# The head of a hybrid MLA and Mamba-2 layer: another way to the root mean square of x, another order of the first loads and splits

### Which function is being tuned?

```python
mod = silu(c) @ w_ada + b_ada        # six vectors of 1024: shift1, scale1, gate1, ...
h   = rms_norm(x, g_pre_mix) * (1.0 + scale1) + shift1
q_lat, kv_lat, k_rope, z, xbc, dt_raw, gate_a, gate_b = split_cols(h @ w_in, IN_SIZES)
attn = mla_attention(q_lat, kv_lat, k_rope, positions, ...) @ w_o_attn
ssm  = mamba2_mixer(z, xbc, dt_raw, ...) @ w_o_ssm
merged = sigmoid(gate_a) * attn + sigmoid(gate_b) * ssm
x = x + gate1 * rms_norm(merged @ w_out, g_post_mix)
h2 = rms_norm(x, g_pre_mlp) * (1.0 + scale2) + shift2
x = x + gate2 * rms_norm(relu(h2 @ w_ff1) ** 2 @ w_ff2, g_post_mlp)

def rms_norm(x, g):
    return x * lax.rsqrt(jnp.mean(x * x, axis=-1, keepdims=True) + EPS) * g
def rope_tables(positions):          # inv = ROPE_THETA ** (-arange(32) / 32)
    ang = positions[..., None] * inv
    return jnp.cos(ang), jnp.sin(ang)
```

### What was edited?

- The sum of squares of x: before, TensorE added the eight squared chunks with 8 matmuls of 512 columns against a matrix of ones, ScalarE took the root of 128x512 and VectorE its reciprocal. After, VectorE adds the eight squared chunks (7 additions of 128x512), TensorE reduces them with 4 matmuls of one column, VectorE scales (128x4), GpSimd raises to the power -0.5 (128x4), TensorE spreads the result with 4 matmuls (step `rep_x`) and ScalarE copies it to `x_inv`.
- The loads: before, x, then `vec`, then the weight units. After, the first two units of W_ada, `vec` (which now also holds the identity, the positions and the frequencies), x, then the other units. The load of `time` is gone.
- The splits of the first weights: units 0 and 1 are split ahead of the spreading of the root, and the others, two at a time, in the odd steps `mod c` (before: in the even ones). `hlo` of chunk c stands between the two `modulate` calls (before: behind them, `x_normed` and the splits).
- The rotary angles and their sine and cosine: before, at the very start; after, a step `ang` in front of the fifth convolution block. Step `kd` moves behind the first block. `AHEAD = 4` equals `RING - 1`, which stood there.

```diff
@@ -61,6 +61,7 @@
 
 RAW = 14
 RING = 5
+AHEAD = 4
 UNIT = 1024
 CB = 512
@@ -146,7 +146,7 @@
 
 
 def steps():
-    order = [("crep",), ("rmsx",)]
+    order = [("crep",), ("rmsx",), ("rep_x",)]
     for c in range(KC):
         order += [("mod", c), ("kb", c)]
     order += [("kv",)]
@@ -154,8 +154,8 @@
     fill = sum([pieces(name, n) for name in ("z", "ga", "gb", "oa") for n in range(GEMMS[name])], [])
     adas = [("ada", m) for m in range(2 * KC, MODS)]
     ql = [("mm", "ql", 0, 0, 2), ("ev", "ql", 0)]
-    before = {0: [("pre",) + BLOCKS[HEAD], ("kd",)], 1: [("pre",) + BLOCKS[HEAD + 1]], 2: [("cc", 0), ("dts",)],
-              3: [("cc_t", 0), ("fold", "ql", 0)], 4: [("dt_sum",), ("seg",)], 5: [("kr",), ("lat",)], 6: [("lat_t",)],
+    before = {0: [("pre",) + BLOCKS[HEAD]], 1: [("kd",), ("pre",) + BLOCKS[HEAD + 1]], 2: [("cc", 0), ("dts",)],
+              3: [("cc_t", 0), ("fold", "ql", 0)], 4: [("dt_sum",), ("seg",), ("ang",)], 5: [("kr",), ("lat",)], 6: [("lat_t",)],
               7: [("uq",)], 8: [("uq_t",)], 9: [("uk",), ("qr_t",)], 10: [("kr_t",)], 11: [("sc",)], 12: [("cc", 1)], 13: [("cc_t", 1)]}
     before |= {14 + kb: [("turn_p", kb)] for kb in range(TB)} | {18: [("pv",)], 19: [("uv",)]}
     behind = {1: [("kvs",)], 2: ql + [("dt_own",)], 4: [("qrms",), ("cc_s", 0)], 5: [("qrep",)], 14: [("cc_s", 1)]}
@@ -272,7 +272,7 @@
     _n = split_of(_s)
     _last = _last if _n is None else _n
 
-    _to = min(_last + RING - (C_UNITS if _s[0] == "cc" else 1), len(SPLITS) - 1)
+    _to = min(_last + min(AHEAD, RING - (C_UNITS if _s[0] == "cc" else 1)), len(SPLITS) - 1)
 
 
     while _to >= 0 and any(STREAM[_u][3] and UNIT_STEP[_u] + LAND_STEPS > _i
@@ -633,10 +629,11 @@
 
     @block.sync
     def _(sp):
-        for q in range(4):
-            sp.dma_start(xt[:, 2 * q:2 * q + 2, :], a["xt"][:, 2 * q:2 * q + 2, :]).then_inc(x_in[q], 16)
-        sp.dma_start(vec[:, :], a["vec"]).then_inc(S["vec_in"], 16)
         for u, (what, n, part, plain) in enumerate(STREAM):
+            if u == 2:
+                sp.dma_start(vec[:, :], a["vec"]).then_inc(S["vec_in"], 16)
+                for q in range(4):
+                    sp.dma_start(xt[:, 2 * q:2 * q + 2, :], a["xt"][:, 2 * q:2 * q + 2, :]).then_inc(x_in[q], 16)
             if u == RAW - 2:
                 sp.dma_start(row[:, :], a["row"]).then_inc(S["row_in"], 16)
                 sp.dma_start(con[:, :], a["con"]).then_inc(S["con_in"], 16)
@@ -686,9 +683,16 @@
                       .then_inc(S["a_done"], 1)
             elif kind == "rmsx":
                 out = free_a(pe, step)
-                for c in range(KC):
-                    pe.wait_ge(S["sq_x"], c + 1)
-                    ins = pe.matmul(out[:, :], ones[:, :], x_sq[c], start=c == 0, stop=c == KC - 1)
+                pe.wait_ge(S["x_sum"], KC - 1)
+                for tb in range(TB):
+                    ins = pe.matmul(out[:, tb:tb + 1], x_sq[0][:, tb * P:(tb + 1) * P], ones[:, 0:1], start=True, stop=True)
+                ins.then_inc(S["a_done"], 1)
+            elif kind == "rep_x":
+                out = free_a(pe, step)
+                pe.wait_ge(S["rstd_x"], 1)
+                for tb in range(TB):
+                    ins = pe.matmul(out[:, tb * P:(tb + 1) * P], lat_rstd[:, tb:tb + 1].broadcast_to([P, P]), ident,
+                                    start=True, stop=True)
                 ins.then_inc(S["a_done"], 1)
             elif kind in ("qrep", "yrep", "rrep"):
                 out = free_a(pe, step)
@@ -969,20 +973,14 @@
                 split[0] += 1
 
         act.dma_start(c_row, a["c"]).then_inc(S["c_in"], 16)
-        act.dma_start(time[:, :], a["time"]).then_inc(S["time_in"], 16)
         for n in range(2):
             ps, free = a_ready(act, ("crep",), n)
             act.activation(silu_c[:, n * CB:(n + 1) * CB], ps[:, :], ACT.Silu).then_inc(free, 1)
         for c in range(KC):
             act.wait_ge(x_in[c // 2], 16)
             act.activation(x_sq[c], xt[:, c, :], ACT.Square).then_inc(S["sq_x"], 1)
-        act.wait_ge(S["half_set"], 4)
-        act.activation(root_of[:, :], eps_col[:, :], ACT.Sqrt)
-        ps, free = a_ready(act, ("rmsx",))
-        act.activation(x_inv, ps[:, :], ACT.Sqrt, scale=1.0 / D, bias=eps_col[:, 0:1]).then_inc(free, 1)
-        act.wait_ge(S["trig"], 1)
-        act.activation(sin[:, :, :], sin[:, :, :], ACT.Sin).then_inc(S["trig_act"], 1)
-        act.activation(cos[:, :, :], cos[:, :, :], ACT.Sin).then_inc(S["trig_act"], 1)
+        hi_of(act, 0)
+        hi_of(act, 1)
         for at, step in enumerate(ORDER):
             kind = step[0]
             if kind == "mod":
@@ -991,9 +989,9 @@
                 act.wait_ge(S["g_set"], c + 1)
                 act.activation(xt[:, c, :], xt[:, c, :], ACT.Identity, scale=g_mix[:, c:c + 1], bias=mod[:, c:c + 1])\
                    .then_inc(S["h_f"], 1)
-                if c % KV_ROWS == 0:
-                    hi_of(act, c)
+                if c % KV_ROWS and c + 1 < KC:
                     hi_of(act, c + 1)
+                    hi_of(act, c + 2)
                 act.wait_ge(S["h_edge"], c + 1)
                 act.activation(hhi[:, c, :], xt[:, c, :], ACT.Copy).then_inc(S["h_hi"], 1)
                 act.activation(h_own[:, c, :], xt[:, c, PREV:WIN], ACT.Copy).then_inc(S["h_own"], 1)
@@ -1041,6 +1039,13 @@
                 taken(act, ("cc_t", step[1]))
                 part = ct[:, step[1] * C_GROUPS:(step[1] + 1) * C_GROUPS, :]
                 act.activation(part, part, ACT.Silu).then_inc(S["ct_v"], 1)
+            elif kind == "rep_x":
+                ps, free = a_ready(act, step)
+                act.activation(x_inv, ps[:, :], ACT.Copy).then_inc(free, 1)
+            elif kind == "ang":
+                act.wait_ge(S["trig"], 1)
+                act.activation(sin[:, :, :], sin[:, :, :], ACT.Sin).then_inc(S["trig_act"], 1)
+                act.activation(cos[:, :, :], cos[:, :, :], ACT.Sin).then_inc(S["trig_act"], 1)
             elif kind == "kv":
                 act.wait_ge(S["kv_done"], 1)
@@ -1180,24 +1185,26 @@
                                      ALU.add, ALU.mult).then_inc(S["g_set"], 1)
 
         def x_normed(c):
+            if c == 0:
+                taken(dve, ("rep_x",))
             dve.tensor_tensor(xt[:, c, :], xt[:, c, :], x_inv, ALU.mult).then_inc(S["x_n"], 1)
 
-        dve.wait_ge(S["time_in"], 16)
...
@@ -1213,8 +1220,16 @@
                 gain(0)
                 continue
             if kind == "rmsx":
-                taken(dve, step)
-                step_v(dve.reciprocal(x_inv, x_inv))
+                for c in range(1, KC):
+                    dve.wait_ge(S["sq_x"], c + 1)
+                    if c > 1:
+                        dve.wait_ge(S["x_sum"], c - 1)
+                    dve.tensor_tensor(x_sq[0], x_sq[0], x_sq[c], ALU.add).then_inc(S["x_sum"], 1)
+                mean(step, D, lat_ms[:, :], P, TB)
+                lo_of(dve, 0)
+                lo_of(dve, 1)
+                continue
+            if kind == "rep_x":
                 dve.wait_ge(S["x_kept"], 1)
                 x_normed(0)
                 continue
@@ -1222,15 +1237,16 @@
                 c = step[1]
                 if c + 1 < KC:
                     modulate(c + 1)
+                dve.wait_ge(S["h_hi"], c + 1)
+                dve.tensor_tensor(hlo[:, c, :], xt[:, c, :], hhi[:, c, :].bitcast(F32), ALU.subtract)\
+                   .then_inc(S["h_lo"], 1)
+                if c + 1 < KC:
                     modulate(KC + c + 1)
                     gain(c + 1)
                     x_normed(c + 1)
-                if c % 2 == 0:
-                    lo_of(dve, c)
+                if c % KV_ROWS and c + 1 < KC:
                     lo_of(dve, c + 1)
-                dve.wait_ge(S["h_hi"], c + 1)
-                dve.tensor_tensor(hlo[:, c, :], xt[:, c, :], hhi[:, c, :].bitcast(F32), ALU.subtract)\
-                   .then_inc(S["h_lo"], 1)
+                    lo_of(dve, c + 2)
                 continue
             if kind == "ada":
                 modulate(step[1])
@@ -1254,7 +1270,9 @@
                     ins.then_inc(S["cv_tap"] if m < 2 * (TAPS - 1) - 1 else done, 1)
                 continue
             splits(at)
-            if kind == "mods":
+            if kind == "ang":
+                angles()
+            elif kind == "mods":
                 dve.wait_ge(S["ada_v"], MODS)
                 dve.tensor_tensor(gp_mix[:, :], mod[:, 16:24], vcol("g_post_mix", 0, KC), ALU.mult)\
                    .then_inc(S["mod_done"], 1)
@@ -1477,9 +1495,7 @@
 
         pool.memset(ones[:, :], 1.0).then_inc(S["half_set"], 1)
         pool.memset(minus_half[:, :], -0.5).then_inc(S["half_set"], 1)
-        pool.memset(eps_col[:, :], EPS).then_inc(S["half_set"], 1)
-        pool.memset(root_of[:, :], 0.0).then_inc(S["half_set"], 1)
-        pool.wait_ge(S["half_set"], 4)
+        pool.wait_ge(S["half_set"], 2)
 
         def inverse(step, v, out, done):
             if step:
```

(58 more changed lines are left out.)

### What does the profiler show before the change?

How to read it: one execution, slowest core, us unless ns; L and a number is a source line. 1 busy time by engine, 2 the same in 40 slices (tenths; PEclk the granted TensorE clock), 3 DMA queues, 4 the chain that set the end, 5 groups by cost and what they waited for, 6 DMA issues and landing times.

```text
span 531.4 us, 5360 instructions; the slowest of 8 cores (517.4 to 531.4 us)
## 1 busy us (share of the span) xinstructions
PE 429.3 (81%) x1925; PEld 252.5 (48%) x1925; DVE 217.4 (41%) x475; ACT 141.1 (27%) x230; POOL 78.0 (15%) x68
## 2 busy tenths in 40 slices
PE   6399998969899899876469989779898649976763
PEld 2198885355476537545246557546432223211111
DVE  3899665353465646244443653175511030000002
ACT  5545485531234314212322123111210000100000
POOL 0022007130014402301112112230000010000000
PEclk9789998698898899987688989969999959999997
DMA  7999994143467742663336728549699999999991
GB/s 232 322 333 319 336 332 146 51 118 112 126 199 235 225 135 78 200 193 128 117 95 179 253 89 253 198 148 252 222 281 332 345 338 291 343 344 323 335 338 44
DMA packets 33148, 118.76 MB, mean 223 GB/s; under 512 B 3809, under 2 KB 4065, under 8 KB 33122
## 3 DMA queue, kind: packets, MB, share of 16 engines
q1 hardware_dynamic: 32976, 118.39, 69.4%
q10 hardware_dynamic: 146, 0.02, 0.0%
HBM read 118.14 MB, written 0.26 MB: 223 GB/s over the span
## 4 chain that ended last, share of the span: by engine, by line
PE 39%; issue 21%; DMA 18%; DVE 15%; ACT 5%; SPq 1%; POOL 0%; POOLq 0%; ACTq 0%; DVEq 0%
DMA raw<-in_w 17%; PE bank L737 9%; PE bank L815 8%; DVE cv L1251 7%; PE bank L726 4%; DVE raw L1166 4%; PE bank L714 2%; PE bank L774 2%; PE bank L691 2%; PE bank L767 2%; PE bank L916 1%; ACT cv L1018 1%; PE bank L718 1%; PE bank L748 1%; PE bank L863 1%
## 5 line engine op out<-in xcount | busy, mean ns | idle before, releaser
L737 PE MATMUL bank<-h_parts,whi 128*128 128x512 f32 x320 | 102.4, 402 | 0.0
L1251 DVE SCALAR_TENSOR_TENSOR cv<-bank,vec,cv 128x255 f32<-128x255 f32 (+1 forms) x144 | 58.3, 472 | 73.0 <-ACT cv L1018 72.9
L555 POOL TENSOR_TENSOR wlo<-raw,whi 128x1024 fp32r<-128x1024 f32 x18 | 46.5, 2589 | 183.8 <-ACT whi L550 183.8
L737 PEld LDWEIGHTS bank<-h_parts,whi 128*128 128x128 f32 x320 | 60.0, 193 | 25.0 <-issue 13.3
L737 PE MATMUL bank<-h_parts,wlo 128*128 128x512 f32 x160 | 62.8, 393 | 0.0
L550 ACT ACTIVATE whi<-raw 128x1024 fp32r<-128x1024 f32 (+1 forms) x36 | 36.1, 1022 | 97.3 <-DMA raw<-in_w 90.2
L1166 DVE CUSTOM_DVE_ANT_0 raw<-raw,silu_c,vec 128x1024 f32<-128x1024 f32 x48 | 59.6, 1277 | 0.6 <-DMA raw<-in_w 0.6
L815 PE MATMUL bank<-raw,xt 128*64 128x512 f32 x160 | 42.2, 615 | 17.9 <-DMA raw<-in_w 15.8
L815 PE MATMUL bank<-raw,h_own 128*64 128x512 f32 (+1 forms) x160 | 45.4, 704 | 0.0
L1443 DVE COPY tmp<-bank 128x512 f32<-128x512 f32 x2 | 1.4, 692 | 99.2 <-PE bank L824 99.2
L815 PE MATMUL bank<-raw,tmp 128*64 128x512 f32 x128 | 32.1, 641 | 5.1 <-DMA raw<-in_w 3.4
(11 more groups left out here) (229 smaller groups left out, 540.3 us busy)
## 6 DMA issues: line engine op xcount, KB each, us to landing
raw<-in_w SPq DMA_DIRECT2D x217, 512.0 KB, 10.6
xt<-in_xt SPq DMA_DIRECT2D x4, 512.0 KB, 7.7
raw<-in_w SPq DMA_DIRECT2D x4, 352.0 KB, 15.8
con<-in_con SPq DMA_DIRECT2D x1, 482.0 KB, 17.1
out<-tmp SPq DMA_DIRECT2D x1, 256.0 KB, 2.1
row<-in_row SPq DMA_DIRECT2D x1, 160.0 KB, 18.5
vec<-in_vec SPq DMA_DIRECT2D x1, 147.5 KB, 9.4
time<-in_time ACTq DMA_DIRECT2D x1, 18.5 KB, 7.1
```

The costliest lines, as they stand in the source:

```text
L555: eng.tensor_tensor(wlo[:, s % RING, 0:n], raw[:, SPLITS[s] % RAW, 0:n], whi[:, s % RING, 0:n].bitcast(F32), ALU.subtract).then_inc(S["w_l ...
L737: ins = pe.matmul(W[n % 2][:, :], wx[:, s % RING, cols], hx[:, k, :], start=k == 0 and m == 0, stop=k == KC - 1 and m == 2)
L1251: ins = dve.scalar_tensor_tensor(place[:, t0:t1], src[:, t0 - back:t1 - back], tap, place[:, t0:t1], ALU.mult, ALU.add)
```

### How fast was the old version?

| | before |
|---|---|
| time, median of 3 runs | 528.55 us (528.03 to 531.81) |
| the profiled execution's own time | 533.16 us |
| its span on the slowest core | 531.4 us |
| busy: TensorE, VectorE, ScalarE, GpSimd | 429.3, 217.4, 141.1, 78.0 us |
| mean granted clock of core 3 | 0.908 |

### What was predicted before the run?

The head was taken as bound first by the inverse root of x, then by TensorE. Chunks ending about 1 us later and 0 to 1.5 us for the sine's table load summed to about +1.5 us: 530.0 us, range 524.0 to 535.5.

### Did it help?

Run time went up by 0.94%.

| | before | after |
|---|---|---|
| time, median of 20 runs each, side by side | 531.58 us | 534.69 us |
| ratio of after to before, 95% interval | | 1.0094 [1.0064, 1.0124] |
| the profiled execution's own time | 533.16 us | 530.66 us |
| its span on the slowest core | 531.4 us (core 3) | 528.5 us (core 7) |
| fifth block's first matmul (end of the head), median of the 8 cores | 65.8 us | 72.2 us |

The change made the kernel slower by 0.94%, about 5.0 us at 531 us (0.0094 x 531). The ratio compares only executions in which neither half of the chip fell behind the other at a lower granted clock, so it is not the quotient of the two medians, which take in all 20. The profiled execution after was the quickest of the 20, so the two spans say nothing of the loss; the ratio does. Stretches of the head, on the other hand, repeat closely from core to core, and they carry the reading.

The account below looks back on a forecast made before the run.

Parts of the forecast that it names:

- Angles, load order and loop together cost about 1.5 us; no change is likeliest.: Whole kernel: about +1.5 us, to 530.0 us; a time within 1% was given a chance of 0.66.
- The root is ready at about 21.5 us, as before.: Head: the inverse root of x would be ready at about 21.5 us, against 21.9 before.
- The landing of x: Loads: behind 1.05 MB of W_ada, x would land near 15.5 us; its last quarter came at 11.5 before.
- The first chunk's matmuls start near 24 us.: Head: with the first splits already done, the first chunk's matmuls would start some 3 us earlier, near 24 us.
- VectorE's loop goes from 9.6 to 11.4 us for two chunks, with 1.8 us idle in each odd step.: Loop over chunks: VectorE waits about 1.8 us per pair for ScalarE's high part, making 11.4 us a pair.
- The forecast end of the head: Head: the last chunk would end near 67 us, about 1 us later than before.
- The angles move into an idle stretch and cost 0 to 1.5 us.: Moved angles: about 5 us of VectorE fit 6.35 us of idle; the sine's table load may cost 0 to 1.5.
- A loop with waits lets the granted clock fall, 536 us: Head loop: waits idle TensorE, its clock falls as to 0.78 before, the sine delays the fifth block: 536 us.

Follow-up runs that it names:

- the later one: Unedited changed kernel compared again with the kernel before, beside the edits of it on the same chip: 1.0043 of the kernel before [0.9991, 1.0096].
- the first run: Changed kernel with the loop over chunks in its old order, run the first time: 1.0139 of the kernel before [1.0046, 1.0232].
- second run: Changed kernel with the loop over chunks in its old order, repeated beside the unedited change: 1.0023 of the kernel before [0.9981, 1.0065].

### Why was the prediction wrong: the loop's pace was right, the root was expected four microseconds too early?

The main cause of the measured outcome: the head, up to the fifth block's first matmul, ends 6.4 us later (72.2 us against 65.8, medians of the eight cores), and the time rose by 0.94%, about 5.0 us. Two parts of the change make the head longer. The first two units of W_ada ahead of x delay the root and with it the first chunk. The new order of splits and low parts makes VectorE, waiting for ScalarE, set the pace of the loop. With the loop alone put back, the head ended at 67.7 us and the kernel took 1.0023 of the time before; with the loads alone put back, 68.1 us and 1.0047; with both, 65.0 us and 0.9981 [0.9934, 1.0028]. Beside them the unedited change showed 71.9 us and 1.0043 [0.9991, 1.0096]. The two gains to the head, 4.2 and 3.8 us, came to 6.9 us together. In the times only the run with both put back stands apart: its interval lies below that of the 1.0094, and all but one of its eight executions compared were quicker than every one of the four of the unedited change beside it. Neither part alone, put back, is shown to gain time; the division between the two causes is read from the heads alone, and why the loads alone, with 3.8 us of head, show no gain in time is open. The new order of the loop has two parts as well, the later splits and the earlier low part; they were only put back together.

**"Angles, load order and loop together cost about 1.5 us; no change is likeliest."** Wrong: about 5 us. The sign was right, the size was not, and the predicted 530.0 us against 528.55 stood for a difference of 0.3% where 0.94% was measured.

**"The root is ready at about 21.5 us, as before."** This is the step that failed. It was ready at 25.62 us (21.89 before). The landing of x was nearly right: near 15.5 us was forecast, and its last quarter was there at about 16.05. But the prediction gave the way from there to the root 6 us, in which the last addition, eight small matmuls, a scaling, a power and a copy had 5. It took 9.6. The timeline after shows it (the copy by GpSimd at 16.16 us is the first to wait for the last quarter alone; start, length, engine, line, instructions, idle before):

```profile
15.34 1.32 ACT L981 ACTIVATE xend<-xt 128x512 f32<-128x512 f32 x2
...
16.16 0.61 POOL L1511 COPY x_own<-xt 128x512 f32<-128x512 f32 x1 [15.20 <-DMA xt<-in_xt]
16.27 1.85 DVE L1227 TENSOR_TENSOR cv<-cv,xend 128x512 f32<-128x512 f32 x2
...
18.22 0.69 DVE L1227 TENSOR_TENSOR cv<-cv,gates 128x512 f32<-128x512 f32 x1
...
19.02 1.78 PEld L688 LDWEIGHTS bank<-ones,cv 128*128 128x128 f32 x8 [13.83 <-issue]
19.06 1.83 PE L688 MATMUL bank<-ones,cv 128*128 128x1 f32 x8 [12.29 <-DVE cv L1227]
...
21.01 2.02 DVE L551 TENSOR_TENSOR wlo<-raw,whi 128x704 fp32r<-128x704 f32 x2
21.17 1.61 POOL L1503 TENSOR_TENSOR lat_rstd<-lat_ms,minus_half 128x4 f32<-128x4 f32 x1 [4.40 <-DVE lat_ms L1211]
22.90 1.78 PEld L694 LDWEIGHTS bank<-vec,lat_rstd 128*128 128x128 f32 x8 [2.09 <-issue]
22.93 2.04 PE L694 MATMUL bank<-vec,lat_rstd 128*128 128x128 f32 x8 [2.04 <-POOL lat_rstd L1503]
```

The additions wait for x quarter by quarter: three of them still follow the addition of the third quarter's first chunk, and the last ends at 18.9 us, 2.9 us after x is there. The matmuls of one column take 1.83 us, nearly as long as those of 128 columns (2.04). Each eight have eight loads of 128x128 weights, and these take 1.78 us both times: 128 times fewer columns saved 0.2 us. The power takes 1.61 us beside VectorE's subtraction of two SBUF tensors (`wlo`), and 1.01 at 87.10 us in the same run, where VectorE's operations beside it took 0.3 us each. From the end of the last addition to the end of the root's copy it is 6.7 us (18.9 to 25.6). Before, the wide sum, root and reciprocal needed 10.4 us from x's last quarter (11.5 to 21.9); so the new way is 0.8 us shorter, and x lands 4.5 us later.

**"The first chunk's matmuls start near 24 us."** They started at 28.49 (26.87 before). The way from the root to them did get shorter, by 2.1 us, now that the first weights are split before the root is there: the root came 3.7 us later, the first matmul only 1.6. With x loaded first, it started at 24.26.

**"VectorE's loop goes from 9.6 to 11.4 us for two chunks, with 1.8 us idle in each odd step."** Right: 11.47 us, and 1.83 us idle for ScalarE's high part. The loop was thus set by the chain of multiplying by the root, gain and shift, two splits, high part, low part and reduction, and no longer by TensorE's 9.3 us for two chunks. From the first matmul to the end of the head it took 44.0 us (28.49 to 72.45), 39.1 before (26.87 to 65.94). The forecast end of the head, near 67, was 5 us early, 4.1 of them from the root. The rest is the forecast's own sum: from 24 us, four pairs of chunks at 11.4 us would end at 69.6 and not near 67. The wait stands in three of the four pairs, which is why the loop ran shorter than four times 11.4.

**"The angles move into an idle stretch and cost 0 to 1.5 us."** On VectorE that held: its sixteen operations ran from 103.50 to 108.40 us, before the 110.11 us at which it had its next work. On ScalarE the table load and the two functions pushed the fifth block's first activation back by 1.9 us, more than the 1.5 allowed: it came at 112.22 against 103.66 us, 8.6 later, where the split ahead of them came 6.7 later. The stretch ahead of it, from the head's end to the last matmul of the decay's ramp, in which the moved `kd` falls, took 35.3 us on six of eight cores before and 35.3 to 35.8 on seven of eight after. With everything of the change in but the late x and the new loop, the kernel took 0.9981 of the time before with a head 0.8 us shorter, so the moved steps cost no more than the interval allows, some 2.3 us (1.5 by its upper end, and the 0.8); a run of them alone gave no usable time, since its cores were granted a lower clock.

**"A loop with waits lets the granted clock fall, 536 us"**, the strongest way to slower. The clock did the opposite. The kernel before showed 0.78 and 0.84 on core 3 in the stretches 13 to 26 and 26 to 40 us, and 1.00 behind them. The changed kernel showed 1.00 on all stretches of the head and on all eight cores, though its TensorE had stood idle for 12.3 us ahead of 19.06 us and had gaps in the loop:

```profile
26.00:40.00 14.00, 11.56 (x51) 10.36 (x52) 11.33 (x20) 6.29 (x11) 1.74 (x3) 1.00 1.01 338
40.00:53.00 13.00, 11.33 (x59) 9.71 (x59) 11.11 (x18) 4.70 (x8) 1.45 (x2) 1.00 1.00 335
```

(core 3 after; the columns are the stretch, its length, the busy time of TensorE, its weight loads, VectorE, ScalarE and GpSimd, the granted clock, the DMA share and GB/s). Over whole executions the eight cores of the changed kernel were granted 0.922 on the mean in the 20-run comparison and 0.927 in the later one, those of the kernel before 0.912 in the later one. That may be why 5.0 and not 6.4 us reach the end; it was not isolated, and the interval of the ratio (3.4 to 6.6 us) holds both. The gaps in the loop are not what raised the mean: with the loop in its old order it was 0.923, and with both parts put back 0.923 too. What these kernels have in common against the one before are the new sum of squares, the early first splits and the moved steps; which of them matters is open.

The Trainium skill, SBUF — State Buffer, section "Who interferes with whom", says that a VectorE instruction with two SBUF inputs contends with a GpSimd instruction that reads SBUF, because both read through one shared interface. The rows agree: the 128x4 power took 1.61 us beside `wlo<-raw,whi` and 1.01 us beside the short operations, and 2.07 us where, with x loaded first, VectorE's two reductions stood beside it in place of `wlo`.

### What carries over to other kernels?

When a wide operation is replaced by a narrow one, count the handovers and not only the elements: here the last additions and five small steps on four engines took 9.6 us from the last input, where wide matmuls, a wide root and a 3.36 us reciprocal took 10.4, and the 4.5 us by which that input came later stayed almost whole. In a loop that two engines pass back and forth, look at what stands between the handover's receipt and its answer: 1.72 us of splits ahead of the high part cost 1.83 us of idle VectorE in three of the four pairs of chunks and took the pace away from TensorE, though VectorE had no more work in the loop than before (9.6 us for two chunks). And where two engines are both within 3% of setting the pace (9.6 and 9.3 us here), a reordering of the one can move the critical path. Last, a gain read at one stage is not yet a gain in time: with the loads put back the head was 3.8 us shorter, and the time, at 1.0047 against 1.0043, showed none of it.

### What did the runs show of the hardware that was not expected?

- A short GpSimd operation can take nearly four times as long beside VectorE: the seam mask of 128x21 took 0.30 us in the first step and 1.09 us beside the splits of W (rows below, of the changed kernel with x loaded first; the splits are the row at 32.48). The kernel before shows the same 1.09 us, at 26.74 us. The mask stands between ScalarE's two passes over a chunk.

```profile
23.15 0.30 POOL L1520 TENSOR_TENSOR xt<-xt,vec 128x21 f32<-128x21 f32 x1 [4.57 <-ACT xt L991]
...
32.48 2.02 DVE L551 TENSOR_TENSOR wlo<-raw,whi 128x704 fp32r<-128x704 f32 x2
33.49 1.09 POOL L1520 TENSOR_TENSOR xt<-xt,vec 128x21 f32<-128x21 f32 x1 [5.38 <-ACT xt L991]
```

- The granted clock of the same stretch of the head differed from core to core and from run to run, and cost the head 3 to 4 us. In the kernel before with its angles moved, all eight cores were granted 0.81 from 40 us on and the head ended at 70.2 us; in the kernel before it ended at 65.8, at a clock of 1.00 from 40 us on. With the loop in its old order, two cores of the first run were granted 0.81 there and ended the head at 71.4 and 72.5 us, the other six 1.00 and 67.2 to 68.9.
- How busy TensorE was in the head does not tell the granted clock. Between 26 and 66 us the changed kernel showed 1.00 on all cores with TensorE busy for 34.2 to 35.9 us of 40; with the loop in its old order (second run) 1.00 on all cores at 36.8 to 38.2 us; with both parts put back 1.00 on six cores at 39.1 to 40.0 us and 0.96 on the two at 37.4 and 38.4; the kernel before 0.93 to 0.95 at 38.1 to 40.0 us.
